# Rows stored for the expert fetch without their norm, an eleventh weight slot, and three weight pieces loaded by halves

**Profiler page.** The page is one execution under the profiler, slowest core; times in us unless marked ns, Lnnn a source line. Parts: engine busy times, 40 slices in busy tenths (PEclk is TensorE's granted clock), DMA queues, the critical chain, the costliest instruction groups (busy, mean ns, idle before and its releaser), DMA issues.

```text
span 969.7 us, 11148 instructions
## 1 busy us (share of the span) xinstructions
PE 839.4 (87%) x4539; PEld 442.4 (46%) x4539; DVE 309.0 (32%) x848; ACT 191.6 (20%) x487; POOL 73.9 (8%) x58
## 2 busy tenths in 40 slices
PE   3999999998999999999888888888868787777874
PEld 3555444444545344455544444444434444443432
DVE  3126796334565564234511111111031101111010
ACT  4023122243344540022211111111001101110010
POOL 1000000000000000000211111111111101110101
PEclk9999999999999999999999999999979999999998
DMA  9970000442530960396699999999999999999992
GB/s 327 364 269 1 0 1 0 174 159 102 193 67 1 285 227 9 136 422 266 241 353 415 412 412 413 414 419 414 407 420 409 417 409 414 412 412 419 408 416 75
DMA packets 59693, 269.39 MB, mean 278 GB/s; under 512 B 6730, under 2 KB 18410, under 8 KB 33012
## 3 DMA queue, kind: packets, MB, share of 16 engines
q1 hardware_dynamic: 51360, 255.98, 66.4%
q0 software_dynamic: 6912, 8.41, 3.7%
q10 hardware_dynamic: 1364, 4.22, 1.1%
HBM read 264.38 MB, written 12.58 MB: 286 GB/s over the span
## 4 chain that ended last, share of the span: by engine, by line
PE 52%; DMA 40%; ACT 4%; DVE 2%; issue 1%; POOL 0%; POOLq 0%; SPq 0%; DVEq 0%; ACTq 0%
DMA ring<-in_w_expert_down 18%; PE bank L957 9%; DMA qk<-in_w_expert_down 8%; PE bank L980 7%; PE bank L1239 6%; PE bank L1068 6%; PE bank L1128 6%; DMA r<-in_w_expert_down 5%; PE bank L829 4%; DMA late<-in_w_expert_down 3%; DMA hT<-in_w_expert_down 3%; PE bank L1024 3%; PE bank L923 3%; PE bank L1250 3%; PE bank L915 2%; PE bank L1053 2%
## 5 line engine op out<-in xcount | busy, mean ns | idle before, releaser
L1239 PE MATMUL bank<-ring,scr 128*64 128x256 f32 x1056 | 118.7, 381 | 16.7 <-ACT scr L801 11.2
L1239 PEld LDWEIGHTS bank<-ring,scr 128*64 128x64 f32 x1056 | 74.9, 137 | 61.0 <-ACT scr L801 12.5
L1760 DVE TENSOR_TENSOR scr<-bank,scr 128x256 f32<-128x256 f32 x32 | 13.6, 424 | 239.9 <-PE bank L1239 239.9
L980 PE MATMUL bank<-hT,ring 128*128 128x512 f32 x192 | 87.9, 595 | 2.1 <-ACT ring L664 2.1
L957 PE MATMUL bank<-ring,hT 128*128 128x512 f32 x192 | 83.1, 593 | 1.1 <-ACT qk L658 1.1
L549 POOL DMA_INDIRECT out_y<-scr,row_i x32 | 49.8, 1558 | 408.1 <-DVE scr L1764 242.5
L829 PE MATMUL bank<-con,scr 128*128 128x128 f32 x368 | 59.4, 294 | 21.8 <-DVE scr L1760 19.4
L1764 DVE SCALAR_TENSOR_TENSOR scr<-bank,weights_out,bias_ada 128x512 f32<-128x512 f32 x32 | 24.0, 751 | 162.6 <-PE bank L1250 162.6
L829 PEld LDWEIGHTS bank<-con,scr 128*128 128x128 f32 x368 | 46.4, 176 | 61.4 <-DVE scr L1760 34.0
L1250 PE MATMUL bank<-ring,scr 128*64 128x512 f32 x256 | 60.2, 613 | 11.3 <-DMA ring<-in_w_expert_down 7.0
L1239 PE MATMUL bank<-qk,scr 128*64 128x256 f32 x384 | 46.4, 397 | 14.0 <-DVE scr L1754 6.8
(11 more groups left out here) (238 smaller groups left out, 974.4 us busy)
## 6 DMA issues: line engine op xcount, KB each, us to landing
ring<-in_w_expert_gate SPq DMA_DIRECT2D x17, 2048.0 KB, 16.0
ring<-in_w_expert_up SPq DMA_DIRECT2D x16, 2048.0 KB, 15.4
ring<-in_w_expert_down SPq DMA_DIRECT2D x16, 2048.0 KB, 15.8
qk<-in_w_expert_down SPq DMA_DIRECT2D x7, 2048.0 KB, 15.6
qk<-in_w_expert_gate SPq DMA_DIRECT2D x6, 2048.0 KB, 15.7
qk<-in_w_expert_up SPq DMA_DIRECT2D x6, 2048.0 KB, 15.7
ring<-in_w_in SPq DMA_DIRECT2D x5, 2048.0 KB, 9.5
ring<-in_w_ada SPq DMA_DIRECT2D x5, 2048.0 KB, 8.6
```

Source lines behind the costliest of these rows:

```text
L980: last = mm(GATE_BANKS[u][:, :], wide(cG[n, half])[:, k, P * d:P * (d + 1)], hT[:, k], start=k == 0, stop=k == KD - 1)
L1239: last = mm(bank[2 + n][64 * h:64 * (h + 1), 0:256], xT[:, k, SLOTS * s:SLOTS * (s + 1)], w[:, k, 256 * h:256 * (h + 1)], start=k == 0, st ...
```

**Old kernel.**

| what | value |
|---|---|
| median time, three runs | 970.19 us |
| the profiled execution: its own time / its span | 971.46 us / 969.7 us |
| TensorE busy, share of the span | 87% |
| VectorE / ScalarE / GpSimd busy | 32% / 20% / 8% |
| moved by DMA, mean | 269.39 MB, 278 GB/s |
| chain that ended last | PE 52%, DMA 40%, ACT 4%, DVE 2% |

**Reference program.**

```python
def hybrid_layer(x, c, ...):
    ...
    merged = jnp.sum(gates * up, axis=2)
    x = x + gt_m * (merged @ w_out)
    h2 = rms_norm(x, g_norm_ffn) * (1.0 + sc_f) + sh_f
    y_ffn = hierarchical_moe(h2, w_group, b_group, w_router, b_router,
                             w_expert_gate, w_expert_up, w_expert_down)
    return x + gt_f * y_ffn

def hierarchical_moe(h, ...):
    ...
    for grp in range(N_GROUPS):
        a = jnp.einsum('td,edf->tef', hf, w_gate[grp])
        u = jnp.einsum('td,edf->tef', hf, w_up[grp])
        hid = jax.nn.silu(a) * u * cw[..., None]
        y = y + jnp.einsum('tef,efd->td', hid, w_down[grp])
```

**Change tried.** The rows go to `xn_rows` as they are after the residual, ahead of the square root. ScalarE's scaled copy into `xn2` is gone, and its squares wait for their own predecessors and no longer for the store. The reciprocal root of each token goes through a third table product to `slot_rstd`, and VectorE multiplies the fetched rows of a pair by it (128 x 1024 elements in place) before TensorE transposes them; `xg` has two buffers instead of three, laid over the spent `gt_m` and `xn2`. The lower half of `scr`, where `merged` was, becomes an eleventh weight slot, filled when the last output product is done, ahead of `r1`; the small tables that used to lie there move elsewhere. The piece for `QK_HIGH` and the first two pieces that are loaded into used slots are each loaded as two halves: the first half when half of the old contents has been used. Of the overflow path (experts with over 64 tokens), only the layout and the third table change.

```diff
-            return (qk[:, 0:WCH], qk[:, WCH:2 * WCH], hT_[:, :], r1[:, :], late[:, :])[i - 5]
-
-        QK_LOW, QK_HIGH, HT, R1, LATE = 5, 6, 7, 8, 9
+            return (qk[:, 0:WCH], qk[:, WCH:2 * WCH], hT_[:, :], r1[:, :], late[:, :], scr[:, 0:WCH])[i - 5]
+
+        QK_LOW, QK_HIGH, HT, R1, LATE, MERGED = 5, 6, 7, 8, 9, 10
...
-        xg = [scr[:, 2048 + 1024 * u:3072 + 1024 * u] for u in range(3)]
+        xg = [gt_m, xn2]
...
-        PIECE_SLOTS = (3, 0, 1, 4, HT, QK_LOW, LATE, 2, QK_HIGH, R1)
+        PIECE_SLOTS = (3, 0, 1, 4, HT, QK_LOW, LATE, 2, QK_HIGH, MERGED, R1)
         NSLOT = len(PIECE_SLOTS)
 
         left = {3: through[cBr[1]], 1: through[cBr[0]], 4: (merge_dve, KD // 2), 0: (merge_dve, KD),
-                LATE: (gt_pe, 3), HT: through[cM[2, 3]], QK_LOW: through[cM[2, 2]], QK_HIGH: through[cO[1]], 2: through[cO[0]]}
+                LATE: (gt_pe, 3), HT: through[cM[2, 3]], QK_LOW: through[cM[2, 2]], QK_HIGH: through[cO[1]], 2: through[cO[0]],
+                MERGED: (o_pe, 2 * NB)}
...
+        HALVED = {i: sem(f"half_in{i}") for i in (PIECE_SLOTS.index(QK_HIGH), NSLOT, NSLOT + 1)}
...
+                dst = piece(e, n).rearrange("p (h n) -> p h n", h=2)
+                if i in HALVED:
+                    if i >= NSLOT:
+                        sp.wait_ge(*piece_landed((i - 3) // 3, i % 3))
+                        sp.wait_ge(half_used[i - NSLOT], 1)
+                        sp.dma_start(dst[:, 0], src[:, 0]).then_inc(HALVED[i], 16)
+                        sp.wait_ge((wg_used, wu_used)[i - NSLOT], 1)
+                    else:
+                        sp.wait_ge(o_half, 1)
+                        sp.dma_start(dst[:, 0], src[:, 0]).then_inc(HALVED[i], 16)
+                        sp.wait_ge(*left[PIECE_SLOTS[i]])
+                    sp.dma_start(dst[:, 1], src[:, 1]).then_inc(piece_in[i % NSLOT], 16)
+                    return
                 if i >= NSLOT:
                     freed = i - NSLOT
                     sp.wait_ge((wg_used, wu_used, wd_used)[freed % 3], freed // 3 + 1)
                     sp.wait_ge(*piece_landed((i - 3) // 3, i % 3))
                 elif PIECE_SLOTS[i] == R1:
                     sp.wait_ge(x1_stored, 16 * NB)
-                    sp.wait_ge(xn2_act, NB)
+                    sp.wait_ge(xn_stored, 16 * NB)
+                    sp.wait_ge(ss2_act, 2 * NB)
                     sp.wait_ge(x1T_pe, 2 * NB)
                     sp.wait_ge(x_got[0], 16)
                 else:
                     sp.wait_ge(*left[PIECE_SLOTS[i]])
-                sp.dma_start(piece(e, n).rearrange("p (h n) -> p h n", h=2), src).then_inc(piece_in[i % NSLOT], 16)
+                sp.dma_start(dst, src).then_inc(piece_in[i % NSLOT], 16)
...
-            pool.wait_ge(o_pe, 2 * NB)
             pool.wait_ge(x1_dve, NB)
-            for u in range(2):
-                nc.gpsimd.memset(xg[u], 0.0).then_inc(xg_zero, 1)
+            nc.gpsimd.memset(xg[0], 0.0).then_inc(xg_zero, 1)
+            pool.wait_ge(ss2_act, 2 * NB)
+            nc.gpsimd.memset(xg[1], 0.0).then_inc(xg_zero, 1)
             pool.wait_ge(xg_zero, 2)
             pool.wait_ge(xn_stored, 16 * NB)
             pool.wait_ge(slots_dve, 2)
 
             def fetch_tokens(i):
-                if i >= 3:
-                    pool.wait_ge(xgT_pe, i - 2)
+                if i >= 2:
+                    pool.wait_ge(xgT_pe, i - 1)
                 nc.gpsimd.indirect_dma_start(
-                    out=xg[i % 3], out_offset=None, in_=xn_dram,
+                    out=xg[i % 2], out_offset=None, in_=xn_dram,
                     in_offset=bass.IndirectOffsetOnAxis(ap=slots_in[:, i:i + 1].bitcast(U32), axis=0),
-                    bounds_check=S - 1, oob_is_err=False).then_inc(x_got[i % 3], 16)
+                    bounds_check=S - 1, oob_is_err=False).then_inc(x_got[i % 2], 16)
...
-            nc.gpsimd.memset(xg[2], 0.0).then_inc(xg_zero, 1)
-            pool.wait_ge(xg_zero, 3)
             pool.wait_ge(row_dve, 1)
             pool.wait_ge(x1_stored, 16 * NB)
-            fetch_tokens(2)
             for i in range(PAIRS):
-                if i + 3 < PAIRS:
-                    fetch_tokens(i + 3)
+                if i + 2 < PAIRS:
+                    fetch_tokens(i + 2)
...
-                    act.wait_ge(xn_stored, 16 * b)
+                    act.wait_ge(ss2_act, 2 * b)
...
             def store_rows(b):
-                act.wait_ge(rstd2_dve, b + 1)
-                nc.scalar.activation(xn2, x_tok[:, b], ACT.Copy, scale=st[:, 2, b:b + 1]).then_inc(xn2_act, 1)
-                act.wait_ge(xn2_act, b + 1)
-                act.dma_start(xn_dram[P * b:P * (b + 1), :], xn2).then_inc(xn_stored, 16)
+                act.dma_start(xn_dram[P * b:P * (b + 1), :], x_tok[:, b]).then_inc(xn_stored, 16)
+
+            def store_out(b):
...
+                store_rows(b)
                 root(b)
-                store_rows(b)
+                store_out(b)
...
+                    if (b, h, k) == (NB - 1, 1, KD // 2 - 1):
+                        last.then_inc(o_half, 1)
...
+            pe.wait_ge(rvals_dve, 1)
+            slot_table(bank[6], in_slot.rearrange("p n b q -> p (n b) q"), tile_rstd, rstd_pe)
...
-                u = i % 3
-                pe.wait_ge(x_got[u], 16 * (i // 3 + 1))
+                u = i % 2
+                pe.wait_ge(xg_dve, i + 1)
...
+                        if 3 * e + n in HALVED:
+                            pe.wait_ge(HALVED[3 * e + n], 16)
...
+                            if e == 0 and k == KD // 2 - 1:
+                                last.then_inc(half_used[n], 1)
...
+            def read_rstd(tab, first, n):
+
+                for s in range(2):
+                    c = slice(SLOTS * s, SLOTS * (s + 1))
+                    by_pair = tab[c].rearrange("p (i s) -> p s i", s=2)[:, s]
+                    mark(v.tensor_copy(slot_rstd[c, first // 2:(first + n) // 2], by_pair))
...
+            step(v.tensor_copy(picked[:, :, 2].rearrange("p (n b) -> p n b", n=2),
+                               st[:, 2].unsqueeze(1).broadcast_to([P, 2, NB])))
+            v.tensor_tensor(tile_rstd, r_hot.rearrange("p n b e -> p (n b) e"), b3(picked[:, :, 2], NE), ALU.mult
+                            ).then_inc(rvals_dve, 1)
...
+            dve.wait_ge(rstd_pe, 1)
+            read_rstd(bank[6][:, 0:NE], 0, NE)
...
+            def normalise(i):
+
+                dve.wait_ge(x_got[i % 2], 16 * (i // 2 + 1))
+                v.tensor_scalar(xg[i % 2], xg[i % 2], slot_rstd[:, i:i + 1], None, ALU.mult).then_inc(xg_dve, 1)
...
+                    if s and i + 1 < PAIRS:
+                        normalise(i + 1)
...
+            own_done()
+            normalise(0)
```

More of the change, by code:

```diff
@@ L157, in build_block @@
         sinks = sb("sinks", [P, 2, HEADS])
-        picked = sb("picked", [P, 2 * NB, 2])
+        picked = sb("picked", [P, 2 * NB, 3])
+        slot_rstd = sb("slot_rstd", [P, ALLPAIRS])
         st = sb("st", [P, 4, NB])
@@ L258, in build_block @@
         r_top = r_top.rearrange("p (u b) -> p u b", u=8)
[L260 to L270, removed]
+        tile_weights = rw(5120, 2 * NB * NE).rearrange("p (u t) -> p u t", u=2 * NB)
+        tile_rstd = rw(5376, 2 * NB * NE).rearrange("p (u t) -> p u t", u=2 * NB)
+        counts = cb.rearrange("p k m -> p (k m)")
+        r_loc, r_cnt = counts[:, 0:P], counts[:, P:P + NE]
+        r_ov = counts[:, P + NE:P + 4 * NE].rearrange("p (u e) -> p u e", u=3)
+        spent = wr.rearrange("p k n -> p (k n)")
+        r_cmp = spent[:, 0:8 * NE].rearrange("p (j e) -> p j e", j=8)
+        r_exp = spent[:, 8 * NE:8 * NE + MAXOVER]
+        r_over = logits.rearrange("p b n -> p (b n)")[:, 0:8 * NB].rearrange("p (u b) -> p u b", u=8)
+        over_slot = rw(5120, 2 * NB * SLOTS).rearrange("p (u q) -> p u q", u=2 * NB)
+        over_vals = rw(5632, 6 * NB * MAXOVER).rearrange("p (u o t) -> p u o t", u=2 * NB, o=3)
+        over_tile = rw(6016, 2 * NB * MAXOVER).rearrange("p (u t) -> p u t", u=2 * NB)
+        r_le = rw(6144, P).rearrange("p (b e) -> p b e", b=NB)
         xn_dram = nc.dram_tensor("xn_rows", [S, D], F32, kind="Internal").ap()
@@ L349, in build_block @@
                                                         sem("sig_act"), sem("merge_dve"))
-        o_pe, x1_dve, ss2_act, rt2_dve, rt2_act, xn2_act = (sem("o_pe"), sem("x1_dve"), sem("ss2_act"),
-                                                            sem("rt2_dve"), sem("rt2_act"), sem("xn2_act"))
+        o_pe, x1_dve, ss2_act, rt2_dve, rt2_act = (sem("o_pe"), sem("x1_dve"), sem("ss2_act"),
+                                                            sem("rt2_dve"), sem("rt2_act"))
         rstd2_dve, crow_pe, router_dve = sem("rstd2_dve"), sem("crow_pe"), sem("router_dve")
@@ L356, in build_block @@
         xn_stored = sem("xn_stored")
+        rvals_dve, rstd_pe, xg_dve = sem("rvals_dve"), sem("rstd_pe"), sem("xg_dve")
         x1T_pe, lg_pe = sem("x1T_pe"), sem("lg_pe")
@@ L360, in build_block @@
```

(31 more changed lines are left out.)

**Predicted.** The weight stream was taken to bound the kernel from about 491 us, so only earlier DMA idle time could be used: 970.2 us less 5.15 for one piece and 0.2 for the halves gives 964.8 us, range 962.5 to 967.5.

**Outcome.** Run time stayed within half a per cent, down by 0.26%.

Over repeated runs of both kernels the changed kernel takes 968.23 us in the median against 970.28 us before; the ratio is 0.9974, with a 95% interval of 0.9965 to 0.9984. By the ratio that is 2.5 us faster (1.6 to 3.4; the two medians differ by 2.1), about half of the 5.4 us forecast, and the time lies above the range of 962.5 to 967.5. The profiled execution took 968.65 us, with a span of 966.7 us.

What follows compares the result with a forecast made beforehand.

Steps and rivals of the forecast that it cites:

- The bound and the idle time: From about 491 to 954.4 us the weight stream binds; savings must come from earlier DMA idle time, 2.8 and 4.1 us.
- The price of a piece: Eleventh slot's 2 MB piece, loaded whole before r1 is issued: 2.097 MB / 407 GB/s = 5.15 us saved.
- The landing of the row store: Last raw row store before the first expert fetch: its landing, and the fetch, unchanged to half a microsecond.
- the sooner issue of the store: Raw row store goes out about 1.6 us sooner, without ScalarE's scaled copy and the wait for the root.
- The scaling and the halves: Before first transposes scaling adds 1.1 to 1.4 us; halves start the next piece 1.7 us sooner; counted as -0.2 us.
- The strongest counter-case of the forecast: MERGED piece delays last row store, fetch and r1 by 5.15 us, scaling adds 1.1: about 971.3 us; chance slower 0.03.

**Why the forecast was half right.**

The changed kernel gained 2.5 us (968.23 against 970.28 us in the median, ratio 0.9974), and 5.4 us had been forecast. The main cause of what is missing: the 2 MB piece of weights for the new eleventh slot runs beside the last store of token rows, for which the first fetch of the expert stage waits. The store took 9.7 us with it and 4.0 us without it.

**The bound and the idle time: right.** The forecast held that the kernel is bound by the weight stream to the end, so that only DMA idle time ahead of it can be used. After the change the stream again ran at 408 GB/s with a DMA share of 1.00 over 391 us. One piece less remained to be loaded in it, and the stretch from the first piece into a used slot to the last landing fell from 463.2 us (86 pieces) to 458.2 us (85 pieces).

**The price of a piece: about right.** It was set at 5.15 us from 2.097 MB / 407 GB/s. By that stretch a piece costs 463.2 / 86 = 5.39 us, since of the 407 GB/s only 389 are weights (2.097 MB in 5.39 us); the rest goes to the token rows that are fetched and added.

**The landing of the row store: wrong, and this is the main cause of the missing gain.** The forecast took the landing of the last store, and with it the fetch and the load into r1, as unchanged to half a microsecond. It knew that the store would share the engines with the eleventh piece, but set that against the sooner issue of the store (1.6 us forecast) and worked out no price for it. This is the step that failed. The store, issued 1.9 us sooner, took 9.7 us instead of 5.4 and landed at 481.6 instead of 479.1 us; the load into r1, the last slot to be filled, waits for the first fetch, and was issued at 487.12 instead of 484.66 us, 2.46 us late. The sum corrected by this one term, -5.35 + 2.46 = -2.9 us, lies inside the measured gain of 1.6 to 3.4 us. That the piece causes it was shown by taking it away: with the eleventh slot unused the store took 4.0 us, and with the piece issued only after the store 4.2 and 4.3 us, against 9.5 to 9.8 us wherever the piece ran beside it. And in time: with the slot unused, all else kept, the kernel took 0.9997 of the time before, so that the slot nets about 2 us and not 5.15.

The traces show two delays of the store. Beside the piece its first packet moved 3.7 to 4.2 us after the issue, and otherwise after 1.8 to 2.2 us. Then it shared: from 476 to 480 us the weight queue moved 135 packets (1.11 MB) and the store queue 133 (0.52 MB), so that the stores, with 4 KB packets against 8 KB, had a third of the bytes. The Trainium skill (DMA: Bandwidth & Descriptors, section on queues, rings and completion order) says that each DMA engine takes turns between the queue rows that have work. The near-equal counts agree with that. Why the first packet comes late beside the piece isn't shown.

**The half clock: not foreseen, and a second cause in some executions.** In the first profile of the changed kernel TensorE's granted clock was 0.50 (1.2 GHz instead of 2.4) from 473 to 479 us, four products that nobody reads took 3.71 us instead of 1.98 us before, and the slot table ended at the same 481.6 us as the store. It is not needed for the loss: in another execution the clock was at 1.00 there, the table was ready at 478.2 us, and the fetch still waited until 481.8 us for the store; and without those four products the time was 0.9975, unchanged. But it hides the repair: with the eleventh piece behind the store and the products kept, the store landed in 4.2 us and the half clock still held the fetch until 482.45 us. With the piece behind the store and the products gone, the kernel took 0.9953 (0.9935 to 0.9971), the lowest of all, though the interval overlaps that of the changed kernel; against the kernel with only the products gone (median 968.82 us) its median was 967.45 us. Counted from the end of the output projection, the fetch started after 10.8 us before the change and after 12.8 to 13.0 us with the piece beside the store. With the slot unused, and with the piece behind the store and the products gone, it started after 11.5 and 11.3 us: there the slot table, slowed by the half clock, ended last.

**The scaling and the halves: right in kind, a little better than forecast.** VectorE's scaling of the fetched rows ahead of the first transposes was forecast at 1.1 to 1.4 us, and loading the first pieces into used slots by halves at 1.7 us the other way. The scaling itself took 0.77 us, and from the landing of the fetch to the transposes it was 1.00 us instead of 0.14, so it cost 0.86 us; the halves brought the next piece forward by 1.7 us (it was issued at 492.89 us, the second half at 494.55). From r1 to the next piece it was 5.77 us instead of 6.57, 0.8 us better where 0.2 us had been counted. With all pieces whole the kernel was 1.2 us slower, with overlapping intervals. Later scalings cost nothing that shows: a piece of the weight stream took 5.39 us before and after.

**A price of the late fetch that came on top in one execution.** Where the clock had stayed at 1.00 up to 484 us, TensorE then idled 3.4 us for the fetched rows (0.84 us before the change), its clock fell to 0.50 in the first expert, and the next piece was issued 8.1 us after r1 instead of 5.8. Of seven profiles of the changed kernel and its variants, six show a clock below 1.00 somewhere between 472 and 480 us, and the one of the kernel before shows none. Whether the change makes the falls more frequent isn't shown, as each profile shows one execution.

The strongest counter-case of the forecast was that the piece stands in front of the last row store and delays store, fetch and r1 by its whole 5.15 us, for 971.3 us. Its price for the store was close, by luck: the store shares the engines with the piece and doesn't wait for its end, yet it took 5.2 to 5.8 us longer with the piece beside it than with the piece absent or behind it. What the case left out is that the store is now issued 1.9 us sooner, and that before the change, behind a whole piece, it had taken 5.4 us and not 4.0. So 4.3 - 1.9 = 2.4 us of the delay reached the fetch. That this is near half of a piece is an accident of these numbers.

What stays open is what the sooner fetch is worth in time to better than a microsecond, as the intervals of the kernels with the piece behind the store overlap that of the changed one; why the store's first packet waits so long beside the piece; and what holding back the output store would give.

**What to carry to other kernels.**

When idle DMA time is filled with a prefetch, look for the small transfer in the same stretch that the critical path waits for, and put a price on it: here a store of 0.5 MB on the path went from 5.4 to 9.7 us beside a prefetch of 2 MB, and half of the gain went with it. Such a prefetch is best issued behind the small transfer, if the idle stretch is long enough for both; here the two kernels in that order measured lowest (0.9953 and 0.9961, against 0.9974). After moving one wait, ask what else ends at about the same time, since the next limit (here the slot table) can stand in the same microsecond.

**What the hardware showed that was not expected.**

A store of 0.5 MB landed in 4.0 to 4.3 us beside about 1 MB of weights, and in 9.5 to 9.8 us beside 3 MB or 4 MB: past some amount it didn't matter how much stood ahead. Before the change, with 2 MB issued 4.4 us ahead, it took 5.4 us. Once two queues were moving data, they took turns by packets and not by bytes (135 packets of 8 KB against 133 of 4 KB in 4 us), so larger packets got the larger share of the bandwidth.

TensorE's granted clock fell from 1.00 to 0.50 in the changed kernel at 473 us in one execution, and at 488 us in another, after the 3.4 us of idle time shown above. Ahead of the fall at 473 us it had been busy for 0.56 us of the microsecond from 472 us, against 0.84 us in the kernel before, where the clock stayed at 1.00; but that share doesn't decide it. With the eleventh slot unused TensorE was busy for 0.39 us of the microsecond from 471 us and for all of the next two, and the clock fell at 474 us; in another execution of the changed kernel it was busy just the same, and the clock stayed at 1.00. What decided isn't shown. The Trainium skill (TensorE: Matmul & The Clock Gate, section on HAM oscillation) tells that a wait for DMA between bursts of products throws TensorE back to the lower clock; the fall at 488 us agrees.
